# Head loop of a fused backbone layer: a step's last eviction, the weight rounding and the row maxima take other places in the order

### What is the reference?

```python
rq, rk, rv, rg, dq, dk, dv, gr, gd = jnp.split(h @ w_in, IN_SPLITS, axis=-1)
...
def block(qblk):
    s = jnp.einsum('bqhcd,bkhcd->bchqk', qblk, k).astype(F32) * scale
    p = jax.nn.softmax(s, axis=-1)
    a = p[:, 0] - lam * p[:, 1]
    return jnp.einsum('bhqk,bkhe->bqhe', a, vf)
...
merged = jax.nn.sigmoid(gr) * ret_out + jax.nn.sigmoid(gd) * diff_out
```

### What was edited?

In each step the eviction of the last product, where VectorE does it, moves on VectorE behind the maxima of the next step ("late"). The rounding of weights ("cv", both parts) moves from its place among a step's products to the next step, ahead of that step's exponentials ("E"); the gates and splits that follow the late product move there too. The part of VectorE that mixes the probabilities moves from S to E, behind those. The two maxima become one instruction over two regions of PSUM. TensorE's order stays, except that in the first step of the second half the first product comes behind the operand transposes of that step.

```diff
+            rounds, late = [], []
             for j, s in enumerate(mine):
                 h, t = steps[s]
                 plan.append(("S", s))
+                plan.extend(late)
                 if j:
                     plan.append(("AT", s - 1))
+                for item in rounds:
+                    emit(item)
                 plan.append(("E", s))
+                rounds = [item for item in share[j] if item[0] == "cv"]
+                late = []
+                after = []
                 for item in share[j]:
-                    emit(item)
+                    if item == ("mm", "wr0", 0, 0) or after:
+                        after.append(item)
+                    elif item[0] == "mm":
+                        emit(item)
+                        held = j + 1 < len(mine) and item == [x for x in share[j] if x[0] == "mm"][-1]
+                        if held and item[3] == 1:
+                            late.append(("late", len(dense) - 1))
+                    elif item[0] != "cv":
+                        if late:
+                            rounds.insert(len(rounds) - sum(x[0] == "cv" for x in rounds), item)
+                        else:
+                            emit(item)
                 if t in (1, 2, 3) and h in extra:
                     prep(*extra[h][t - 1])
                 if j:
                     plan.append(("PV", s - 1))
                     if t == 0:
                         plan.append(("H", h - 1))
+                for item in after:
+                    emit(item)
+            for item in late + rounds:
+                emit(item)
...
                 elif e[0] == "dense":
+                    if e[1] not in late_evicted:
+                        dense_item(e[1])
+                elif e[0] == "late":
                     dense_item(e[1])
...
                     dve.wait_ge(pe_scores, s + 1)
-                    dve.tensor_reduce(mx[:, 0:1], score[0][:, 0:n], AXX, ALU.max)
-                    link(dve.tensor_reduce(mx[:, 1:2], score[1][:, 0:n], AXX, ALU.max))
+                    link(dve.tensor_reduce(mx[:], psf[:, 2 * N512:6 * N512].rearrange("p (c n) -> p c n", c=2)[:, :, 0:n], AXX, ALU.max))
                     dve.tensor_scalar(neg_mx[:, s % 2, :], mx[:], -DH ** -0.5, None, ALU.mult).then_inc(max_ready, 1)
+                elif e[0] == "E":
+                    s = e[1]
+                    h, t = steps[s]
                     dve.wait_ge(exp_done, 2 * s + 2)
```

More of the change, by code:

```diff
@@ L339, in emit @@
         def emit(item):
-            if item[0] in ("cv", "split", "gate", "rope"):
+            if item[0] in ("cv", "split", "gate", "rope", "late"):
                 plan.append(item)
@@ L560, in build @@
                 spill_at[e[1:]] = len(spill_at)
+        late_evicted = {e[1] for e in plan if e[0] == "late"}
         last_of = {s: where[("mm", s, PT)] for s in SECTIONS[1:]}
```

### Where does the old version spend its time?

One profiled execution on the slowest core, in us unless ns is written; L12 is line 12 of the kernel. 1 busy time (PEld: TensorE's weight loads), 2 busy tenths in 40 slices (PEclk: granted clock), 3 DMA queues, 4 the chain that ended last, 5 costly groups with the idle time before them and its releaser, 6 DMA issues.

```text
span 1243.6 us, 13974 instructions
## 1 busy us (share of the span) xinstructions
PE 1095.8 (88%) x5475; PEld 775.2 (62%) x5475; DVE 516.5 (42%) x873; ACT 411.0 (33%) x812; POOL 96.4 (8%) x104
## 2 busy tenths in 40 slices
PE   3999999889999999999998899899993989787774
PEld 2666688777886777777877676687882333222321
DVE  3421115746345455451535666465567111110116
ACT  4431222112145565552227555332330121111113
POOL 0000001111000000000000101000021111111001
PEclk9999999989999999999999999899995999998996
DMA  8757622211321312213230211662637889999955
GB/s 299 261 194 241 234 68 68 69 43 34 111 68 36 108 52 81 90 60 119 85 118 1 65 52 60 253 272 75 237 149 276 336 337 423 421 420 421 420 223 238
DMA packets 70445, 221.23 MB, mean 178 GB/s; under 512 B 9361, under 2 KB 19914, under 8 KB 56178
## 3 DMA queue, kind: packets, MB, share of 16 engines
q1 hardware_dynamic: 65346, 208.35, 45.1%
q0 software_dynamic: 4608, 10.49, 2.2%
q10 hardware_dynamic: 432, 1.57, 0.3%
HBM read 205.68 MB, written 21.00 MB: 182 GB/s over the span
## 4 chain that ended last, share of the span: by engine, by line
PE 59%; DMA 13%; DVE 9%; ACT 7%; issue 7%; SPq 3%; POOL 1%; ACTq 0%; DVEq 0%; POOLq 0%
PE ps L1048 37%; DMA arena<-in_moe_w_up 8%; PE ps L1282 7%; PE ps L1206 3%; PE ps L1295 2%; ACT arena L1610 2%; PE ps L1236 2%; ACT w_high L1434 1%; PE ps L1220 1%; DMA h_rows<-arena 1%; DVE mx L2073 1%; PE ps L944 1%; DVE w_low L1787 1%; DVE mx L2074 1%; PE ps L1079 1%
## 5 line engine op out<-in xcount | busy, mean ns | idle before, releaser
L1048 PE MATMUL ps<-w_high,h_high 128*128 128x512 f32 x600 | 242.2, 404 | 3.0 <-DVE arena L1882 2.3
L1048 PE MATMUL ps<-w_high,h_low 128*128 128x512 f32 x600 | 235.1, 392 | 0.0
L1048 PE MATMUL ps<-w_low,h_high 128*128 128x512 f32 x600 | 234.9, 392 | 0.0
L1787 DVE TENSOR_TENSOR w_low<-w_loaded,w_high 128x2048 fp32r<-128x2048 f32 x44 | 100.8, 2290 | 177.0 <-ACT w_high L1434 176.9
L1282 PE MATMUL ps<-arena 128*64 128x512 f32 x512 | 125.8, 648 | 19.6 <-DMA arena<-in_moe_w_up 14.2
L1048 PEld LDWEIGHTS ps<-w_high,h_high 128*128 128x128 f32 x600 | 113.7, 189 | 38.5 <-issue 12.1
L1048 PEld LDWEIGHTS ps<-w_high,h_low 128*128 128x128 f32 x600 | 113.4, 189 | 24.6
L1048 PEld LDWEIGHTS ps<-w_low,h_high 128*128 128x128 f32 x600 | 113.7, 190 | 22.3
L1434 ACT CAST w_high<-w_loaded 128x2048 fp32r<-128x2048 f32 x44 | 84.0, 1909 | 76.3 <-DMA w_loaded<-in_w_in 43.7
L1282 PEld LDWEIGHTS ps<-arena 128*64 128x64 f32 x512 | 42.1, 148 | 101.1 <-issue 101.1
L1542 ACT COPY arena<-ps 128x512 f32<-128x512 f32 x55 | 32.2, 586 | 173.4 <-PE ps L1048 173.4
(11 more groups left out here) (288 smaller groups left out, 1622.6 us busy)
## 6 DMA issues: line engine op xcount, KB each, us to landing
w_loaded<-in_w_in SPq DMA_DIRECT2D x32, 1024.0 KB, 5.8
arena<-in_moe_w_gate SPq DMA_DIRECT2D x32, 1024.0 KB, 13.0
arena<-in_moe_w_up SPq DMA_DIRECT2D x32, 1024.0 KB, 19.1
arena<-in_moe_w_down SPq DMA_DIRECT2D x32, 1024.0 KB, 19.7
arena<-in_w_ada SPq DMA_DIRECT2D x24, 1024.0 KB, 5.5
gates<-arena SPq DMA_DIRECT2D x20, 256.0 KB, 2.0
arena<-y_rows SPq DMA_DIRECT2D x10, 512.0 KB, 7.9
arena<-in_x_sample SPq DMA_DIRECT2D x8, 512.0 KB, 9.1
```

Of the source, the lines that this page charges most:

```text
L1048: mm = pe.matmul(out, x[:, t, kk * P:(kk + 1) * P], w[w_buf(i)][:, k, :], start=(begins and k == 0 and j == 0), stop=(k == HK - 1 and j == ...
L1787: dve.tensor_tensor(w_lo[b][:], w_raw[b], w_hi[b][:].bitcast(F32), ALU.subtract).then_inc(w_split, 1)
```

### How long did it take before?

| What | us |
|---|---|
| median of 3 runs (1239.77 to 1243.26) | 1241.28 |
| profiled execution, its own time | 1245.46 |
| its span | 1243.6 |
| TensorE (PE) busy | 1095.8 (88%) |
| VectorE (DVE) busy | 516.5 (42%) |
| ScalarE (ACT) busy | 411.0 (33%) |
| share of PE in the chain that ended last | 59% |
| share of DVE, of ACT, in that chain | 9%, 7% |
| all `w_low` on DVE, 44 of mean 2290 ns | 100.8 |
| all `w_high` on ACT, 44 of mean 1909 ns | 84.0 |
| maxima on DVE L2073, 40 of mean 822 ns | 32.9 |

### What was expected?

TensorE was taken to bound the first half, VectorE and ScalarE's chain many steps of the second. 4 x 2.5 + 3 x 2.55 - 4 x 1.4 = +12 and -3.5 led to 1249.5 us, range 1242 to 1257.

### Did it help?

New time over old: 1.0159, so slower.

| | before | after |
|---|---|---|
| median, us | 1242.27 (4 runs) | 1262.09 (4 runs, 1260.77 to 1266.35) |
| ratio, 95% interval | | 1.0159, 1.0138 to 1.0179 |
| span of the profiled execution, us | 1243.6 | 1264.5 |

The profiled execution of the changed kernel took 1266.35 us, 4.3 above its median, and that of the kernel before 1245.46, 3.2 above. So the traces of these two differ by about as much as the medians do.

A forecast was written before the change was run, and what follows sets the result against it.

The forecast's parts named there:

- The rounding wait: First half, t = 2: the second product starts at about 541.55 instead of 538.95, 2.5 us once in each of four heads.
- The bank wait: First half, three heads with a prep between: the product waits for its bank, 1.95 us in t = 3, about 0.6 in t = 4.
- What comes back in the first half: First half: rounding no longer delays the values' read between scores and transposes, so 1.4 us a head comes back.
- The second half: Evictions and rounding go into the wait for the exponentials; sum over this half's heads -3.5 us.
- the last head: Second half, head without preps: gains about 3 us.
- The first and the third head: Second half, heads with first units: gain some 1 us together, since mixing waits behind 2.29 of rounding.
- The second: Second half, second head: loses its gain to the bank waits and 0.7 us more.
- The rival: First half's waits fall into existing gaps, second half sheds most of 18 us TensorE idleness: about 1230 us; chance faster 0.10.
- One maximum instead of two: One instruction for the two maxima: saves little.

### Why was the prediction half right: both waits were foreseen, their price was not?

**The main cause.** The change gives TensorE, the engine that bounds the first half of the heads, two waits it did not have, and half its clock behind some of them. First, the weights of a unit are rounded a step too late, and the second product of t = 2, the third of a head's five steps, waits for them: with this one rounding back in its old place the kernel took 1252.1 instead of 1262.1 us. Second, where transposes for the next head stand between two steps' products, the next product gets the very PSUM bank whose eviction is held back behind the maxima: with the eviction held back only elsewhere the kernel took 1247.4 us. With both undone it took 1237.7 us, and the kernel before 1243.6 beside it, so these two account for the whole loss and more.

**Direction, right.** It was forecast slower, at 1249.5 us (1242 to 1257), from these two waits; 1262.1 lies above the range.

**The rounding wait, right.** Forecast: 2.5 us in each of four heads, by ScalarE's copy, 1.93 of rounding and 2.29 for the rest of the weights. Measured: TensorE stood idle 2.44 us, and the step went from 9.53 to 12.24 us, 2.7 each. With this rounding back in its place the median fell by 10.0 us, just the sum forecast, and that is in part luck: in the trace the four steps gave back 10.8, and 3.2 more came from two bank waits that were not followed by slow products in that run.

**The bank wait, mis-sized; this is the term that failed: the products behind it were priced at full speed.** Forecast: 1.95 us in t = 3 and 0.6 in t = 4, three heads, 7.65 in the first half, and in the second half's second head just enough to end 0.7 slower. The trace has the wait in t = 3 at 1.85 us, near the forecast; in t = 4 the products began 0.86 us behind the start of the transposes instead of 0.60. But in t = 3, behind the wait, two products took 7.35 us instead of some 5.5, since the granted clock was 0.57 at their start: matmuls of 512 columns started 0.43 us apart instead of 0.23. The steps t = 3 and t = 4 together took 22.1 us; without the late eviction 18.1; with TensorE kept multiplying through the wait, so that the clock stayed up, 20.5. So the waits cost 2.4 a head, close to the 2.55 forecast, and the slow products 1.6 on top: 4.0 a head and 12 in the first half. In the second half's second head the same happened twice: 39.6 us, against 35.4 before, 32.9 without the bank waits and 36.4 to 36.5 with them filled, near the 36.1 that the forecast comes to. The prediction took every product at its full-speed duration, in a sum that put new idle time in front of them. In the traces the two halves grew by 20.4 us (19.6 and 0.8), where 12 - 3.5 = 8.5 had been forecast; of the 11.9 between, some 8 are the slow products behind bank waits (3 x 1.6 and 3.2).

The Trainium skill ("TensorE: Matmul & The Clock Gate", Part 1) puts the rule shortly: activity releases the throttle, and idleness brings it back. The runs agree: with TensorE kept multiplying through both kinds of wait, the clock stayed at 1.00 through the whole first half and the kernel took 1257.7 us. That is 4.4 us less by the medians and 8.2 by the steps of the profiled executions, of some 20; the waits themselves are the larger part. The clock's part can't be put to one kind of wait. With the bank waits alone filled, the kernel still took 1261.3 us, because low clock then appeared behind the rounding waits (12 matmuls 4.59 instead of 3.01 us).

**What comes back in the first half, over-sized.** Forecast: 1.4 us a head, 5.6 in all, because the rounding no longer delays the read of the values. Measured with both waits out: t = 3 and t = 4 took 18.1 instead of 19.0, so 0.9; in the fourth head the changed kernel shows 0.45, so some 3.2 in all. TensorE's idle time ahead of the transposes in t = 4 fell from 1.28 to 0.48 us, not to nothing: this step's scores are short, and ScalarE's read still comes late.

**The second half, right in the last head.** It gained 3.5 us (27.6 to 24.1; about 3 forecast). The first and the third head, with the first units, were to gain some 1 together and gained nothing (34.63 to 34.85, 33.12 to 32.93). In the first, products behind transposes that waited 1.76 us were slow too (12 matmuls 3.74 us instead of 2.75); with the eviction held back only where no transposes stand between, they were not, and this head took 33.24. The second spoilt the sum: -3.5 forecast for this half (the terms named come to -3.3), +0.8 measured.

**The rival** was that the waits fall into gaps that exist and the second half sheds its idle time, for about 1230 us. (That idle time was 16.0 us rather than 18: TensorE was busy 126.0 of the 142.0 us from 649 to 791.) The first half absorbed hardly anything of the waits: 2.7 and 2.4 us show between one step's maxima and the next. The second half did shed 6 us, once its bank waits were gone (130.7 to 124.8).

**One maximum instead of two:** as forecast, little. The pair took 1.83 us from the first one's start to the second one's end (two instructions of 0.96 and 0.95 that overlap), the one takes 1.76.

### What carries over to other kernels?

Holding an eviction back into another engine's wait is free only if the next product does not need that bank; work out who is next in the bank, item by item, since an odd number of tenants between steps turns an alternation of two into a repetition. The Trainium skill ("Perfetto Trace Analysis", Optimizing Tensor Performance, Matmuls) asks for products that rotate through banks so that an eviction overlaps the next product. Here they did rotate, and the overlap broke where a transpose took the other turn. And if a change puts idle time in front of matmuls, price the matmuls behind it at the low clock too, at least in the upper bound.

### What was not expected of the hardware?

The lower clock is not a fixed price of one wait. The same bank wait, with 1.8 us of idle TensorE, was followed by 7.35 us for 24 matmuls in the changed kernel and by 5.79 with the rounding that is needed early back in its old place, where only the second head had the slow step (10.87 against 9.31 and 9.28 us in the heads beside it). With no bank wait left, the low clock showed behind the rounding wait of the fourth head (12 matmuls 4.58 us) and not behind those of the first three. Filling one kind of wait sent the low clock behind the other kind; filling both ended it in that half. What decides which of several waits is followed by the low clock stays open; no run here separates it.
